# DeltaNet units in a software pipeline, and expert gate/up on pairs of tiles, in a two-layer hybrid diffusion step

## What was changed

In the DeltaNet stage the preparation of unit n + 1 is issued in pieces (`beside(m)` on TensorE, and calls at fixed levels on DVE and ACT) within the levels of unit n. A and AQ get a second buffer in spare memory, the work tensors move to other PSUM banks (key products and sums in 2 and 3, ada loads and state products in 6 and 7, follow in the bank of lead), AS goes into E. Ada loads: four before unit 0's key products, then three in each of units 0 to 3. In the expert stage ten of the eleven gate/up loads hold two tiles f for four blocks k in place of one tile for eight; the weights are laid out so beforehand; a group of two tiles ends every second load, and Silu, product, transposes, cast and subtraction go by groups. Cut to what is spoken of:

```diff
-ADA_UNIT = 4
+ADA_EARLY = 4
+ADA_UNIT = 3
...
+                def spread_sums(n):
                     for d in range(2):
...
+                        t = dn_units[n][d]
+                        pe.wait_ge(v_pre, V_PRE * (UNITS_DN * l + n))
                         for h in range(4):
                             col = gct[:, gcol[d][t] + h:gcol[d][t] + h + 1]
-                            mm = pe.matmul(bank(b + 2, h * P, (h + 1) * P), col.broadcast_to([P, P]), ident,
+                            mm = pe.matmul(bank(2 + d, h * P, (h + 1) * P), col.broadcast_to([P, P]), ident,
                                            start=True, stop=True)
-                        mm.then_inc(s_dn[d], 1)
...
-                        if n == 0:
-                            pe.wait_ge(s_scond, 2 * l + 2)
-                        conditioning(*ADA_BLOCKS[n + 1], (3, 7))
+                        mm.then_inc(s_pre, 1)
...
+                def key_products(n, d):
+                    U, t = UNITS_DN * l + n, dn_units[n][d]
+                    cols = slice(t * P, (t + 1) * P)
+                    if d:
+                        pe.wait_ge(v_pre, V_PRE * U + V_MUL)
+                    else:
+                        pe.wait_ge(v_pre, V_PRE * U + V_DIF + 1)
+                    for r in (0, 1):
...
+                    mm.then_inc(s_pre, 1)
...
+                def turn_first(n):
+                    U = UNITS_DN * l + n
+                    pe.wait_ge(v_pre, V_PRE * U + V_MUL + 2)
                     for d in range(2):
-                        pe.wait_ge(g_dn[d], gb + 5)
-                        pe.wait_ge(v_dn[d], vb + 3)
+                        pe.wait_ge(g_pre, G_PRE * U + G_AS + d)
                         for h in range(4):
...
+                            mm = pe.transpose(bank(2 + d, h * P, (h + 1) * P), E[:, d, h, :], ident)
+                        mm.then_inc(s_pre, 1)
+                spread_sums(0)
+                pe.wait_ge(s_scond, 2 * l + 2)
+                conditioning(ADA_FIRST, ADA_MORE, (6, 7))
+                for d in range(2):
+                    key_products(0, d)
+                turn_first(0)
+                for n, tiles in enumerate(dn_units):
+                    U = UNITS_DN * l + n
+                    vb, ab, pb = (c * U for c in (DN_V, DN_A, DN_PE_N))
+                    A_, AQ_ = As[n % 2], AQs[n % 2]
+                    def beside(m):
+                        if n == UNITS_DN - 1:
+                            return
+                        i = ada_in_unit(n, 0)
+                        if m == 1:
+                            spread_sums(n + 1)
+                            pe.wait_ge(v_rs, 2 * U)
+                            rows_of(i, (6, 7))
+                        elif m == 2:
+                            columns_of(i, (6, 7))
+                            rows_of(i + 1, (6, 7))
+                        elif m == 3:
+                            columns_of(i + 1, (6, 7))
+                            key_products(n + 1, 0)
+                        elif m == 4:
+                            key_products(n + 1, 1)
+                        elif m == 5:
+                            pe.wait_ge(v_rs, 2 * (U + 1))
+                            rows_of(i + 2, (6, 7))
+                        else:
+                            columns_of(i + 2, (6, 7))
+                            turn_first(n + 1)
                     for m in range(1, NLEV):
                         for d in range(2):
-                            pe.wait_ge(v_dn[d], vb + 2 + 2 * m)
+                            if m == 1:
+                                pe.wait_ge(v_pre, V_PRE * U + V_XT + d)
+                            else:
+                                pe.wait_ge(v_dn[d], vb + 2 * (m - 1))
...
+                        for d in range(2 if m > 1 else 0):
+                            if m > 2:
+                                pe.wait_ge(a_dn[d], ab + m - 2)
+                            elif n:
+                                pe.wait_ge(v_st[d], U)
+                            for h in range(4):
+                                mm = pe.transpose(bank(4 * d + 1, h * P, (h + 1) * P), XT[:, d, h, :], ident)
+                            mm.then_inc(s_dn[d], 1)
+                        beside(m)
+                        for d in range(2):
+                            pe.wait_ge(v_dn[d], vb + 2 * m - 1)
...
+                for p in range(GU_LOADS):
+                    q, G = m_load(i, p), GROUPS * i + p // 2
+                    n = m_tiles(p // 2)
                     pe.wait_ge(v_mlo, q + 1)
...
+                    if G >= 2 and p % 2 == 0:
+                        pe.wait_ge(v_mh, G - 1)
+                    ks = range(4 * (p % 2), 4 * (p % 2) + 4) if n == 2 else range(KD)
+                    hi, lo = (r32(w).rearrange("p (k c) -> p k c", k=len(ks)) for w in (M_HIGH[q % M_HI], M_SLOT[q % M_SLOTS]))
+                    for kk, k in enumerate(ks):
...
-                            mm = pe.matmul(bank(h % 2, 0, 2 * P), r32(x[:, cols]), w[:, k, :],
+                            mm = pe.matmul(bank(G % 2, 0, n * 2 * P), r32(x[:, cols]), w[:, kk, :],
...
+                    if m_ends(p):
+                        mm.then_inc(s_mgu, 1)
+                    if m_turned(p) is not None:
+                        turn_hidden(i, m_turned(p))
...
+                def decay(n):
+                    for d in range(2):
+                        act.wait_ge(v_pre, V_PRE * (UNITS_DN * l + n) + V_DIF + d)
+                        link(act.activation(E[:, d], E[:, d], ACT.Abs))
+                        act.activation(E[:, d], E[:, d], ACT.Exp, scale=-1.0).then_inc(a_dec, 1)
+                decay(0)
+                for i in range(ADA_FIRST, ADA_MORE):
+                    condition(i)
+                    condition_end(i)
...
+                    for m in range(1, NLEV):
+                        for d in range(2 if m > 1 else 0):
...
+                        if n == UNITS_DN - 1:
+                            continue
+                        if m == 1:
+                            decay(n + 1)
+                            condition(i)
+                        elif m == 2:
+                            condition_end(i)
+                            condition(i + 1)
+                        elif m == 3:
+                            condition_end(i + 1)
+                        elif m == 5:
+                            condition(i + 2)
+                        elif m == 6:
+                            condition_end(i + 2)
...
+                    if m_ends(p):
+                        G, n = GROUPS * i + p // 2, m_tiles(p // 2)
+                        act.wait_ge(s_mgu, G + 1)
+                        if G >= 2:
...
+                    if m_turned(p) is not None:
+                        hidden_turned_high(i, m_turned(p))
...
+                        if m_ends(p):
+                            G, n = GROUPS * i + p // 2, m_tiles(p // 2)
+                            v.wait_ge(a_msg, G + 1)
...
+                                            ALU.mult).then_inc(v_mh, 1)
+                        if p < UF and m_turned(p) is not None:
+                            hidden_turned_low(i, m_turned(p))
                         n = q + 2
                         if n < ALL_M:
                             moe_low(n)
...
+                def differences(n):
+                    for d in range(2):
+                        v.wait_ge(s_pre, S_PRE * (UNITS_DN * l + n) + S_SUM + d)
+                        if UNITS_DN * l + n:
+                            v.wait_ge(g_pre, G_PRE * (UNITS_DN * l + n - 1) + G_XX + d)
+                        v.tensor_tensor(E[:, d], out4(2 + d), wide(dirs(gct, d, dn_units[n][d]), P), ALU.subtract).then_inc(v_pre, 1)
...
+                def decayed_products(n, d):
+                    v.wait_ge(s_pre, S_PRE * (UNITS_DN * l + n) + S_KQ + d)
+                    v.wait_ge(g_pre, G_PRE * (UNITS_DN * l + n) + G_DEC + 2 * d)
...
+                def begin_inverse(n):
+                    for d in range(2):
+                        if n:
+                            v.wait_ge(s_dn[d], DN_PE_N * (UNITS_DN * l + n) - 1)
+                        v.wait_ge(s_pre, S_PRE * (UNITS_DN * l + n) + S_FIRST + d)
+                        v.tensor_tensor(XT[:, d], id4, out4(2 + d), ALU.subtract).then_inc(v_pre, 1)
...
+                        if m == 1 and more:
+                            differences(n + 1)
+                        if m == STATE_LEVEL + 1:
+                            right_sides(0)
+                        if m == 5 and more:
+                            decayed_products(n + 1, 1)
                         for d in range(2):
                             x = changing4(XT[:, d], d, m)
...
+                        if m == 3 and more:
+                            decayed_products(n + 1, 0)
+                        if m == STATE_LEVEL + 1:
+                            right_sides(1)
+                    if more:
+                        begin_inverse(n + 1)
...
```

(18 more changed lines are left out.)

272 lines of the change are left out of this document (116 added, 156 removed).

## What the kernel has to compute

```python
m = jax.nn.silu(cond) @ w + b                       # adaLN: six vectors of 1024 per layer
# DeltaNet, per chunk, head and direction
decay = jnp.exp(jnp.where(incl, gc[..., :, None] - gc[..., None, :], -jnp.inf))
a_mat = jnp.where(strict, jnp.einsum('nbhck,nbhsk->nbhcs', kb, k) * decay, 0.0)
sol = lax.linalg.triangular_solve(a_mat, rhs, left_side=True, lower=True, unit_diagonal=True)
attn_q = jnp.einsum('nbhck,nbhsk->nbhcs', q, k) * decay
v_new = val - jnp.einsum('bhck,bhkv->bhcv', kcd, S)
o = jnp.einsum('bhck,bhkv->bhcv', qd, S) + jnp.einsum('bhcs,bhsv->bhcv', aq, v_new)
S = S * cd[..., None, None] + jnp.einsum('bhck,bhcv->bhkv', kt, v_new)
# experts
y = y + gates[:, e:e + 1] * ((jax.nn.silu(t @ wg[e]) * (t @ wu[e])) @ wd[e])
```

## Baseline

| | |
|---|---|
| median of three runs (lowest, highest) | 3169.7 us (3167.36, 3171.79) |
| profiled execution, its span | 3170.23 us, 3168.5 us |
| granted TensorE clock over the span | 0.935 |
| busy: TensorE matmul, DVE, ACT, POOL | 90%, 56%, 42%, 10% |
| DeltaNet, first level to last matmul | 304.98 to 532.88 and 1633.39 to 1861.06 us |
| expert stage | about 2250 to 3110 us; slices of 79 us at 353 to 376 GB/s |
| ada load, issue to landing | 5.1 us for 1 MB |

### Profiler output for the unedited kernel

The page is one execution under the profiler, slowest core; times in us unless marked ns, Lnnn a source line. Parts: engine busy times, 40 slices in busy tenths (PEclk is TensorE's granted clock), DMA queues, the critical chain, the costliest instruction groups (busy, mean ns, idle before and its releaser), DMA issues.

```text
span 3168.5 us, 51508 instructions
## 1 busy us (share of the span) xinstructions
PE 2837.7 (90%) x21524; PEld 2519.5 (80%) x21524; DVE 1781.9 (56%) x2706; ACT 1319.6 (42%) x1934; POOL 332.3 (10%) x334
## 2 busy tenths in 40 slices
PE   6998887997899999979988879978699999999992
PEld 5997776666899899769967756667699989999992
DVE  2244445667632222342534456666588888888886
ACT  2123222445232122131332224442477777777773
POOL 0002222000200000100012120011100000000002
PEclk9998988899999999979988979999899999999996
DMA  5234121000121212332122110003699999999993
GB/s 212 77 123 144 59 105 41 19 1 1 54 81 61 91 69 70 110 121 73 58 87 108 56 59 1 1 4 131 256 374 353 367 358 362 366 355 379 353 366 122
DMA packets 76517, 477.43 MB, mean 151 GB/s; under 512 B 10224, under 2 KB 13808, under 8 KB 26864
## 3 DMA queue, kind: packets, MB, share of 16 engines
q1 hardware_dynamic: 52672, 316.84, 26.7%
q0 software_dynamic: 23616, 157.30, 13.3%
HBM read 455.49 MB, written 27.53 MB: 152 GB/s over the span
## 4 chain that ended last, share of the span: by engine, by line
PE 76%; DVE 10%; ACT 5%; issue 4%; DMA 3%; POOL 1%; SPq 0%; DVEq 0%; ACTq 0%
PE psum L1299 15%; PE psum L1196 10%; PE psum L838 8%; PE psum L1321 8%; PE psum L1226 5%; PE psum L1149 4%; PE psum L864 3%; PE psum L1096 3%; DMA ring<-in_ada 2%; PE psum L962 2%; PE psum L1054 2%; PE psum L972 2%; ACT stage_rounded L1604 2%; PE psum L985 2%; PE psum L777 2%
## 5 line engine op out<-in xcount | busy, mean ns | idle before, releaser
L1299 PE MATMUL psum<-stage_rounded 128*128 128x256 f32 x3728 | 571.6, 287 | 11.5 <-DVE stage_rounded L1682 4.8
L1299 PEld LDWEIGHTS psum<-stage_rounded 128*128 128x128 f32 x3728 | 512.9, 191 | 28.3 <-DVE stage_rounded L1682 12.1
L1682 DVE TENSOR_TENSOR ring_rounded<-ring,stage_rounded 128x2048 fp32r<-128x2048 f32 (+1 forms) x145 | 319.2, 2215 | 2.4 <-ACT stage_rounded L1604 2.4
L1682 DVE TENSOR_TENSOR stage_rounded<-stage,stage_rounded 128x2048 fp32r<-128x2048 f32 (+1 forms) x144 | 317.8, 2222 | 0.0
L1604 ACT CAST stage_rounded<-ring 128x2048 fp32r<-128x2048 f32 (+1 forms) x145 | 269.2, 1862 | 43.9 <-PE psum L1321 28.8
L1604 ACT CAST stage_rounded<-stage 128x2048 fp32r<-128x2048 f32 (+1 forms) x144 | 268.5, 1868 | 45.0 <-PE psum L1321 28.4
L1321 PE MATMUL psum<-stage_rounded 128*128 128x512 f32 x940 | 252.1, 394 | 0.1
L1500 ACT ACTIVATE stage<-psum,arena 128x640 f32<-128x640 f32 (+1 forms) x180 | 126.4, 706 | 230.3 <-DVE arena L2008 230.3
L1299 PE MATMUL psum<-ring_rounded,stage_rounded 128*128 128x256 f32 x760 | 215.5, 284 | 0.0
L1321 PEld LDWEIGHTS psum<-stage_rounded 128*128 128x128 f32 x940 | 175.2, 188 | 42.9 <-DVE stage_rounded L1682 3.7
L1096 PEld LDWEIGHTS psum<-stage 128*128 128x128 f32 x1008 | 133.9, 203 | 68.4 <-issue 35.0
(11 more groups left out here) (318 smaller groups left out, 5934.3 us busy)
## 6 DMA issues: line engine op xcount, KB each, us to landing
ring<-in_ada SPq DMA_DIRECT2D x48, 1024.0 KB, 5.1
ring<-in_moe_gu SPq DMA_DIRECT2D x48, 1024.0 KB, 7.3
ring<-in_moe_gu POOLq DMA_DIRECT2D x47, 1024.0 KB, 7.5
stage<-in_moe_gu SPq DMA_DIRECT2D x46, 1024.0 KB, 7.6
stage<-in_moe_gu POOLq DMA_DIRECT2D x46, 1024.0 KB, 7.4
ring<-in_unit SPq DMA_DIRECT2D x22, 1024.0 KB, 4.8
stage<-in_moe_down SPq DMA_DIRECT2D x22, 1024.0 KB, 7.6
stage<-in_moe_down POOLq DMA_DIRECT2D x22, 1024.0 KB, 7.9
```

Source lines behind the costliest of these rows:

```text
L1299: mm = pe.matmul(bank(h % 2, 0, 2 * P), r32(x[:, cols]), w[:, k, :], start=(k == 0 and m == 0), stop=(k == KD - 1 and m == 2))
L1682: v.tensor_tensor(r32(w), w, high(M_HIGH[q % M_HI][:, 0:n]), ALU.subtract).then_inc(v_mlo, 1)
```

## On the chip

New time over old: 0.9727, so faster.

The changed kernel takes 3080.9 us (median of four runs, 3079.9 to 3092.5), the kernel before 3168.5 in the same comparison: ratio 0.9727 with a 95% interval of 0.9712 to 0.9743, so 87 us less. The forecast was 3085. A second profiled execution (`after_again`, 3081.9 us) has neither at that length.

A forecast was written before the change was run, and what follows sets the result against it. It took DeltaNet to lack work between dependent steps, and gate/up to be paced by TensorE and DVE's chain together. From 3170.2 profiled, less 68 for DeltaNet and 17 for the experts, it forecast 3085 us, range 3046 to 3125.

The forecast's parts named there:

- DeltaNet units: DeltaNet levels: units with the next unit's preparation inside take 39.3 us each (28.1 levels and products, 10.6 inserted, 0.6 waits).
- Unit 4: Last DeltaNet unit of a layer, nothing beside it: 31.5 us, from 28.1 plus open DVE steps, DVE's tail and ACT's copies.
- Prologue: Before unit 0's levels: longer by 3.7 us in layer 0 and 6 in layer 1, together +10, bounds nothing and +15.
- the tail: Prologue's serial chain from last ada column through key products, DVE, POOL's mask and transposes: 11 us at half clock, 8 at full.
- DeltaNet in all: Whole DeltaNet stage, both layers: levels save 78.2 us, prologues cost 10, so -68.
- Expert stage: Gate/up loads in the experts: 1.0 us saved an item, 17 us for 17 items.
- The walk of the loads: Gate/up load starts in an expert item, derived from DVE's chains and TensorE's spacing; down starts at 34.27 us.
- I price this at nothing: Expert weight transfers: shorter items want 370 GB/s instead of 363; slices already reach 376, so no cost.
- TensorE's pace: Rival, expert stage: gate/up falls to TensorE's own 32.3 us, saving 52 us, total 3050; chance 0.11.
- That the stage gains nothing: Rival, expert stage: transfers or a dearer pair leave no gain, total 3102; chance 0.11.
- Waits between the levels: Rival, DeltaNet: inserted work issued too early stalls the level chain, 44 us a unit, 38 more, 3123; chance 0.11.
- POOL and DVE excluding each other: Slower rival, DeltaNet levels: POOL's operations block DVE steps, up to 11.8 us more a unit, 3179; chance 0.04.

The follow-up runs named there:

- after_again: The changed kernel run once more, unaltered, for a second profile: 3081.9 us.
- turns_between_leads: Changed kernel with each unit's turn of d=0 put back between the two leads at levels 2 to 6: 3091.0 us, ratio 0.9743.
- prologue_order: Changed kernel with unit 0's key products interleaved among the ada loads of the prologue: 3062.0 us, ratio 0.9659.
- gate_up_256: Changed kernel with each 512-column gate/up matmul issued as two of 256, grouping kept: 3094.4 us, ratio 0.9754.
- split_first: Changed kernel with DVE's split of load q+2 ahead of its product for load q and the turned group's subtraction: 3052.5 us, ratio 0.9617.
- split_first_prologue: Changed kernel with both DVE's split moved ahead of product and subtraction and the key products interleaved in the prologue: 3024.3 us, ratio 0.9536.
- before_split_first: Kernel before, with only DVE's split of load q+2 moved ahead of the product for load q: 3137.9 us, ratio 0.9888.

## Review

### Why the prediction was right

**DeltaNet units.** Right in mechanism, each unit 2.6 us too dear. Forecast 39.3, measured 36.70: 0.6 of waits that do not occur; 0.2 in the inserted work (10.4 for 10.6); 1.8 in the levels, which I priced at 28.1 from a timeline with leads and turns alternating. Of this, 1.1 is that order, shown by turns_between_leads. The starts in the two traces place the remaining 0.7: 0.3 more in the leads and turns of levels 2 to 5, 0.35 in the follows, which took longer where they waited for ACT's copies than the 0.15 each that I took off, 0.1 in level 1; no run isolated them. Unit 0, partly at half clock, took 37.8, so unit 0 gives 1.5, units 1 to 3 give 2.6 each, and unit 4 takes 0.9 back: 8.5, which is why the levels of layer 0 saved 47.6 instead of 39.1 (layer 1: 48.1).

**Unit 4.** Forecast 31.5, measured 32.35 (458.97 to 491.32): DVE's tail costs 2.3 us in one wait, behind which the leads and turns from 463.59 to 467.2 run mostly at half clock, and ACT's copy costs 0.33 in each of four levels and 0.16 in one. In layer 1 the same wait stands, the clock stays at 1.00, and unit 4 takes 30.85.

**Prologue.** Layer 0 as forecast: +3.6 for +3.7. Layer 1: +8.8, where I took +6 with bounds to +7.5. The step that failed is the clock and one transfer: the tail took 11.3 us here too, the half-clock value, where I had bounds of 8 and 11, and the ada loads ended 0.7 us sooner and not 1.6, for TensorE waited 3.1 us for the fourth to land (2.6 before). In layer 0 two small misses cancelled: the ada loads ended 5.8 us sooner and not 5.4 (the two sums took 1.95 together and not 2.07 each), and the tail took 11.3 and not 11. That the prologue is a chain in series and not work is shown by prologue_order.

**DeltaNet in all.** The sum was -68 and is -77: levels -95.7, prologues +12.4, and three terms that I did not have: the trace of after reaches the stage 2.5 us later, which is scatter and not the change (the same code reached it at 279.2 in gate_up_256, at 281.4 in after_again and at 283.2 in after), and the attention behind it takes 2.1 and 1.6 us more, its first 67 us in layer 0 at a granted clock of 0.64 instead of 0.69; 0.2 elsewhere.

**Expert stage.** The walk of the loads held to tenths: TensorE's start of the fourth load, the sixth, the eighth, the ninth and the tenth stands in after at 8.7, 14.9, 21.0, 24.4 and 28.3 us of its item (the one from 2528.40) (forecast 8.72, 14.82, 21.07, 24.34, 28.28), down at 34.4 (34.27). An item is 49.83 where 49.7 was forecast. The term is still 9 or 10 instead of 17, by those 0.13 an item (2 us) and mostly by the step "I price this at nothing" for the transfers (5 us, the mean item of the second profile being 50.12). They are hidden in most items only: ACT waited 25.8 us for landings in its fifteen items, 2.6 before. The slices that I took for proof (up to 376 in my table; the page has one of 379) are means over 79 us and say nothing of when single loads land.

**The rivals.** TensorE's pace, 32.3 us for gate and up, is not reached by the change, but was to be had: split_first's items are 49.83 - 47.37 = 2.5 us shorter, which leaves 31.9 of the 34.4. That the stage gains nothing is not what happened, but late landings, its reason, took back what the term lacks. Waits between the levels: none in eight units. POOL and DVE excluding each other: DVE's masked halves last what they lasted, by line over the levels of layer 0 (busy, mean ns, idle before):

```profile
L2059 DVE TENSOR_TENSOR stage<-psum,stage 128x256 f32<-128x256 f32 x60 | 24.6, 422 | 17.7 <-PE psum L1034 10.7 <-PE psum L1037 6.2
```

422 ns against 423, with POOL's twelve operations now among them. By the Trainium skill's SBUF — State Buffer (Who interferes with whom) these instructions, with one input in SBUF, are free of the lock; the row agrees.

So the mechanisms held, but that the total came within 5 us is luck: two errors of opposite sign, 9 us too little in the DeltaNet stage and 7 too much in the experts', nearly cancelled.

### What to carry to other kernels

When the bounding engine waits in a chain, look first at what stands ahead of the last link in the list of the engine that it waits for: moving DVE's split in front of two instructions that wait saved four times what restructuring the tiles did. Independent work put between dependent steps pays twice if both are chains, but a pipeline has a first unit, and its prologue needs the same interleaving as the rest. Once the compute order is right, transfers that were hidden at 363 GB/s can decide at 384. And one late load can cost twice, as a wait and as half clock behind it.

### What the runs showed of the hardware

- A change on TensorE between matmuls on 64x64 tiles and on the whole array costs 0.14 us, in a stream without waits (turns_between_leads, 2.30 against 2.02 us for two changes).
- Weight streams on one core: 378 GB/s over fifteen items cost TensorE nothing (DMA share 0.97); where an undisturbed item runs at 384 to 392 GB/s (split_first and split_first_prologue), others take up to 4.8 us more, and the means are 379 and 384. The Trainium skill's HBM Reference (Specifications) has a share of 358 with the partner core streaming and 425 alone; the undisturbed items of these runs lie between, 392 at the most.
- TensorE's granted clock stood at 0.50 for 6.8 us behind a wait of 3.5 us (after, 2655.21 to 2662.0). Behind a wait of 2.3 us it fell in unit 4 of layer 0 and stayed at 1.00 in unit 4 of layer 1.
- What makes single transfers late stays open. The changed kernel, at 362 and 367 GB/s over fifteen items, had items in which TensorE waited for them, where before_split_first at 378 had none. With the paired tiles one and the same load was late in all ten traces, and in after five of the nine waits of ACT of 1 us and more are for the ninth load of an item, always an even number of items apart. So the place of a load in the weights or in the stream matters; no run isolated which.
